# Three reorderings in a one-core mixer and expert kernel: last expert rows, mixing gates, gate pieces

## What was changed

Five things move; no operation is added or taken away.

- VectorE's row additions are left out of the last four expert steps (b = 124 to 127) and done by the loop behind them.
- SyncE waits for the attention's end and loads the mixing gates ahead of its wait for a free ring slot (the first output tile being done), no longer behind it.
- In a unit with four turned blocks the third of its gate pieces stands between the second and the third block, no longer behind the fourth.
- In a "cmp" unit it stays where it was.
- TensorE no longer waits for all eight gated blocks before its first output tile; the waits for each block (`xn_lo`) stay.

```diff
@@ SyncE
             for n in range(STREAM["w_in_2"], N_STREAM):
-                sp.wait_ge(tile_done, n - RING + 1)
-                if n - RING == STREAM["w_in_2"]:
-                    sp.wait_ge(shift, 3)
                 if n - RING == STREAM["o_nsa"]:
                     sp.wait_ge(at_out, len(UNITS))
...
                     for t in range(8):
                         sp.dma_start(GT2[:, 2 * t:2 * t + 2, :], gates_dram[2 * t:2 * t + 2, :, :].rearrange("d p t -> p d t"))\
                             .then_inc(gates_loaded[t], 16)
+                sp.wait_ge(tile_done, n - RING + 1)
+                if n - RING == STREAM["w_in_2"]:
+                    sp.wait_ge(shift, 3)
                 sp.dma_start(ring[:, n % RING, :], stream[dram_of(n), :, :]).then_inc(w_loaded[n % RING], 16)
@@ VectorE
             for b in range(4, 128):
                 for step in (product, low_up, low_act):
                     step(b)
-                if b >= 14:
+                if 14 <= b < 124:
                     look()
                     if b % 8 == 4:
                         look()
@@ TensorE, turn_probs
                 for x, (kt, tiles) in enumerate(turns(kind)):
                     chunk = CHUNKS[u] + x
+                    if x == 2:
+                        fill(1)
                     if chunk >= 2:
                         pe.wait_ge(at_copied, chunk - 1)
@@ TensorE, the loop over the units and its end
                 turn_probs(u)
-                fill(1)
+                if UNITS[u][0] == "cmp":
+                    fill(1)
             values(len(UNITS) - 2)
-            pe.wait_ge(o_ready, 8)
```

## What the kernel has to compute

```python
# first block: retrieved experts, every token picks 8 x 16 of 16384
u = jnp.take(expert_down, ei, axis=0)
act = gelu(einsum("btd,bthkd->bthk", xi, u))
vv = jnp.take(expert_up, ei, axis=0)
y = einsum("bthk,bthkd->btd", gi * act, vv)
h = rmsnorm(h + y, final_norm_w)

# second block: per head the three attentions (and eight windowed heads beside them)
p = softmax(q k^T * scale - slope * dist)      # masked
o = p v
y_a = (merge_heads(o_a) * silu(z_a)) @ w_o_nsa
y_b = (merge_heads(o_b) * silu(z_b)) @ w_o_swa
m_a, m_b = split(merge, 2)                     # projected from the block's input
y = (sigmoid(m_a) * y_a + sigmoid(m_b) * y_b) @ w_out
x = x + gate * rms_norm(y, g_post)
```

## The kernel as it stood

| what | value |
|---|---|
| median time | 2562.37 us |
| the profiled execution's own time | 2566.0 us |
| its span | 2564.2 us |
| PE busy | 2410.8 us (94%) |
| DVE busy | 1699.8 us (66%) |
| ACT busy | 1114.4 us (43%) |
| POOL busy | 901.2 us (35%) |
| chain that ended last | PE 66%, DVE 15%, DMA 8%, POOL 4%, ACT 3% |
| 1965 to 2050 us (end of the expert stage) | PE 68.84 busy of 85.00, DVE 76.39 |
| 2245 to 2450 us (attention) | PE 187.14 busy of 205.00, DVE 120.70, ACT 124.69, POOL 82.99 |
| 2450 to 2510 us (output projection) | PE 54.21 busy of 60.00 |

### One profiled run, no edit

How to read it: one execution, slowest core, us unless ns; L and a number is a source line. 1 busy time by engine, 2 the same in 40 slices (tenths; PEclk the granted TensorE clock), 3 DMA queues, 4 the chain that set the end, 5 groups by cost and what they waited for, 6 DMA issues and landing times.

```text
span 2564.2 us, 36822 instructions
## 1 busy us (share of the span) xinstructions
PE 2410.8 (94%) x12698; PEld 2013.1 (79%) x12698; DVE 1699.8 (66%) x3051; ACT 1114.4 (43%) x2046; POOL 901.2 (35%) x814
## 2 busy tenths in 40 slices
PE   7999999999999999999999999988888899999987
PEld 5888778888888887779999999866666578965666
DVE  5762245554579787786888767898888953255654
ACT  4432333333333234776666533433333443255643
POOL 4000022223200100007776675787777410134412
PEclk9999999999999999999999999999999989999998
DMA  4222211102222445997999999999999922621141
GB/s 183 92 98 90 90 58 50 49 28 86 103 99 83 139 148 204 399 381 247 354 347 327 326 379 373 347 385 388 386 388 386 346 74 98 199 74 50 59 148 41
DMA packets 190652, 519.52 MB, mean 203 GB/s; under 512 B 25824, under 2 KB 79200, under 8 KB 189632
## 3 DMA queue, kind: packets, MB, share of 16 engines
q1 hardware_dynamic: 139360, 351.95, 38.3%
q0 software_dynamic: 46560, 139.10, 15.0%
q10 hardware_dynamic: 4608, 26.92, 2.6%
HBM read 456.54 MB, written 56.62 MB: 200 GB/s over the span
## 4 chain that ended last, share of the span: by engine, by line
PE 66%; DVE 15%; DMA 8%; POOL 4%; issue 4%; ACT 3%; SPq 0%; DVEq 0%; ACTq 0%; POOLq 0%
PE ps L2111 64%; DMA work<-gate_matrix 6%; DVE work L1845 3%; POOL acts L685 2%; DVE look_lo L1704 2%; POOL work L694 1%; PE ps L2671 1%; DVE up_lo L1872 1%; DMA work<-dram_stream,acts 1%; DVE act_lo L1878 1%; DVE work L1723 1%; DVE work L1715 1%; DVE work L1867 1%; DVE work L1717 1%; POOL work L759 1%
## 5 line engine op out<-in xcount | busy, mean ns | idle before, releaser
L694 POOL DMA_INDIRECT work<-dram_stream,acts x256 | 335.9, 1312 | 413.4 <-PE ps L2111 237.9
L2111 PE MATMUL ps<-x_hi,down_hi 128*128 128x384 f32 (+1 forms) x1120 | 401.3, 358 | 4.7 <-DVE ring_lo L1697 4.7
L2111 PE MATMUL ps<-x_hi,ring_lo 128*128 128x384 f32 (+1 forms) x1136 | 400.6, 353 | 0.0
L2111 PE MATMUL ps<-x_lo,down_hi 128*128 128x384 f32 (+1 forms) x1120 | 394.6, 352 | 0.0
L1845 DVE SCALAR_TENSOR_TENSOR work<-work,acts 128x1024 f32<-128x1024 f32 x254 | 325.2, 1280 | 20.5 <-DMA work<-dram_stream,acts 15.4
L2111 PE MATMUL ps<-xn_lo,w_hi 128*128 128x512 f32 x728 | 286.2, 393 | 0.0
L2111 PE MATMUL ps<-xn_hi,w_hi 128*128 128x512 f32 x672 | 272.2, 405 | 7.7 <-ACT work L1261 4.4
L1039 ACT ACTIVATE down_hi<-ring 128x1024 fp32r<-128x1024 f32 x128 | 135.7, 1060 | 323.6 <-PE ps L2111 323.1
L2111 PE MATMUL ps<-xn_hi,ring_lo 128*128 128x512 f32 x696 | 274.8, 395 | 0.0
L2111 PE MATMUL ps<-up_hi,act_hi 128*128 128x512 f32 x512 | 216.2, 422 | 57.7 <-DVE act_lo L1878 56.9
L2111 PE MATMUL ps<-work 128*128 128x128 f32 (+7 forms) x1912 | 262.7, 305 | 5.3 <-DVE work L1597 1.6
(11 more groups left out here) (450 smaller groups left out, 4831.9 us busy)
## 6 DMA issues: line engine op xcount, KB each, us to landing
ring<-dram_stream SPq DMA_DIRECT2D x529, 512.0 KB, 5.4
hidden<-acts SPq DMA_DIRECT2D x128, 192.0 KB
gate_matrix<-work ACTq DMA_DIRECT2D x4, 4096.0 KB, 15.6
work<-hidden SPq DMA_DIRECT2D x32, 512.0 KB, 12.7
work<-gate_matrix SPq DMA_DIRECT2D x32, 512.0 KB, 15.2
look_values<-acts ACTq DMA_DIRECT2D x24, 256.0 KB, 5.7
work<-dram_stream,acts POOLq DMA_INDIRECT x256, 7.8
mix_gates<-work SPq DMA_DIRECT2D x16, 256.0 KB, 3.8
```

Of the source, the lines that this page charges most:

```text
L694: pool.indirect_dma_start(ROW[:, n % ROWS, :], None, up_rows, bass.IndirectOffsetOnAxis(ap=ROW_IDX[:, 1 - second, col:col + 1], axis=0))\
L2111: return nc.tensor.matmul(o, lhsT, rhs, start=start, stop=stop, skip_group_check=True)
```

## Expected

The prediction took TensorE to stand idle at three places for something that isn't its own work; 3.5 (expert stage) + 5 (attention) + 6 (output) = 14.5 us, so 2548 us, with a range of 2541 to 2555.

## Measured

Change in run time: -0.9%.

The changed kernel takes 2539.48 us (median of 4 runs, 2538.59 to 2542.56) against 2563.39 us before (4 runs, 2559.25 to 2564.49). The ratio is 0.991 with a 95% interval of 0.9894 to 0.9925: faster by 0.9%, and more so than forecast, 23.9 us instead of 14.5.

What follows compares the result with a forecast made beforehand.

Steps and rivals of the forecast that it cites:

- the end of the expert stage: Last expert steps: five additions leave the last low parts' path, and VectorE's idle time can be won; 3.5 us taken.
- the attention: 24 TensorE waits for ScalarE's copy of a turned block, 9.2 us in all; moved gate pieces win 5 us.
- the output stage: Idle 3.01 us before the first tile and 2.29 us before the third go; 6 us with a shorter clock dip.
- what would come back: Attention: part of the gain turns into more waiting for GpSimd's weights or a gate tile's copy; 5 of 9.2 us kept.
- gave each wait 0.4 us: Attention: a gate piece of three matmuls, about 0.7 us, covers a copy wait of 0.4 us.
- The fear that the blocks, coming later, would slow the whole loop: Attention: latency-bound loop, 24 units lose 0.7 us each, 17 us against some 9.5 won, 2570 us; slower by over 0.2%: 0.02.
- the last low parts ready 4.5 us earlier: End of the expert stage: five additions leave the path of the last low parts, ready about 4.5 us earlier.
- capped the gain at the 3.44 us: End of the expert stage: only VectorE's 3.44 us idle before adding the expert output can be won; 3.5 us taken.

## Looking back

### Why the prediction was right in direction and too small

**The direction was right.** All three places gave time. The forecast was 14.5 us (3.5 for the end of the expert stage, 5 for the attention, 6 for the output stage), and the median moved by 23.9 us, to 2539.48. The parts add up: the medians moved by 3.4 us with the row additions alone and by 14.0 us with the gate piece alone, and the output stage is 6.3 us shorter in the trace of the whole change.

**The attention was mis-sized, and this is the main cause.** In 24 of the attention's 32 units TensorE waited for ScalarE's copy of a turned block, and the change puts a piece of independent gate work (three matmuls) into that wait. The prediction counted these waits by their idle time, 9.2 us for 24, took off what would come back as other waits, and kept 5 us. With the moved gate piece alone the kernel took 2549.44 us against 2563.45, a ratio of 0.9946 (0.9929 to 0.9963), or 13.8 us; in its trace the attention became 12.8 us shorter. The step that failed is the one that gave each wait 0.4 us, the idle time of the row, as its price. From start to start the same ten transposes and four matmuls took 2.83 us with the wait and 2.13 us without it, so each wait cost 0.70 us, of which the trace shows 0.42 as idle. In the eight units with seven transposes the wait cost 0.60 us and showed 0.32. That makes 16 x 0.70 + 8 x 0.60 = 16.0 us; less the 3.9 us that came back as other waits of TensorE it is 12.1, and the attention of the whole change became 12.2 us shorter. The balance of idle time was in fact forecast almost exactly: it fell from 17.8 to 12.5 us, by 5.3. The other 7 us stood in TensorE's busy time, for the most part as the ends of matmuls that nothing overlapped. The busy row says so: 187.14 us in the attention's 205 us before, 180.30 us in 193 us after, for the same matmuls (1067 and 1069 in the rows).

The clock doesn't explain the 12.2 us: each of the two traces has one short stretch at the low clock between the first unit and the end of the last, of about the same weight (granted clock 0.72 from 2344 to 2350 us before, 0.66 from 2426 to 2431 us after). The trace of the moved piece alone has none there, so up to 1.7 us of its 12.8 (0.28 of those 6 us) may be the clock.

The Trainium skill, page "TensorE: Matmul & The Clock Gate", section "Step-by-step: what each phase is for", states this: the end of one matmul, in which its last column runs through the array, overlaps with the next one's begin, and a matmul that stands alone can't hide it. By that rule, the trace agrees in kind: the overlap that a wait destroys is 0.25 us here, with ends that the profile models.

The row of the weight loads was the better witness before the change. In the attention of the kernel before it shows (us in total, times, longest):

```profile
PEld ps L2671 <- ACT work L1307: 17.7, 39, 0.7
```

This is the idle time of TensorE's weight loads (PEld) that ended with ScalarE's copy, and it is near the 16.0 us that the waits cost. Of the changed kernel it shows:

```profile
PEld ps L2673 <- ACT work L1307: 2.9, 17, 0.4
```

That is 14.8 us less where the matmul row shows 9.2 less. Less the 3.9 us that came back as other waits of the matmul row, it makes 10.9 us, closer to the 12.2 that the stage gained than the 5.3 of the matmul row.

**That the gain hangs on the covered wait is shown.** With the piece one block later, where it covers no wait, the kernel took 2564.6 us against 2563.45 (ratio 1.0004, 0.9995 to 1.0014) and the waits for the copy were there again with 9.1 us.

**What would come back was foreseen in kind and in size.** The waits for a gate tile's copy grew by 2.8 us and those for GpSimd's weights by 1.1. The fear that the blocks, coming later, would slow the whole loop of 32 units, up to 2570 us, did not come true: the stage became shorter by what TensorE saved.

**The end of the expert stage: 3.5 us forecast, 3.8 us measured alone, with luck.** With the row additions moved alone the kernel took 2560.01 us (ratio 0.9985, 0.9976 to 0.9995). In single traces the stage gains 4.1 us with this part alone, 6.0 with the whole change and 7.7 with the whole change but the gates loaded late. The prediction had the last low parts ready 4.5 us earlier because five additions leave their path; four do (the fifth stood behind them already), and they gave 5.0 us. It then capped the gain at the 3.44 us that VectorE stood idle before its first addition of the expert output. That was right for this first addition, which gained 3.3 us. It was wrong for what follows: ScalarE's copies of TensorE's results, which the next additions and sums wait for, moved by the full 5.0 us of the last low part. In the trace with the additions moved alone VectorE met a late transfer of the expert gates and waited 2.12 us for it, so the low part gained 2.8 us there, and this is one reason why the alone run came near the forecast.

What is above the 5.0 us, 1 us in the whole change, came late in the stage, where its last products ran at a granted clock of 0.59 for 12 us before and of 0.72 after. It did not come from the clock that is easiest to see: TensorE's waits of 3.46 and 2.07 us in the expert steps were followed by a granted clock of 0.55 for 9 us, and with the waits shortened to 0.87 us it stayed at 1.00 there, but what TensorE won by this it waited for ScalarE's copies (0.8 us before, 3.3 us after). That the clock is the cause of the 1 us is argued from these rows and wasn't tested.

**The output stage: 6 us forecast, 6.3 us in the trace.** Both of TensorE's idle times, 3.01 us before the first output tile and 2.29 us before the third, fell away, and TensorE had nothing new to wait for behind them (its last wait is 1.3 us long as before, and one wait of 0.5 us where there had been two of 2.8 in all). They were two separate delays: with the gates loaded late again the second came back with 2.23 us and the first did not. That kernel took 2544.92 us, 5.4 us more than the whole change; in its profiled execution, 5.9 us longer than that of the whole change, 2.4 us of this lie in the output stage, and 3.6 us are a delay in code that is the same in both. How much the dropped wait for all gated blocks gives by itself wasn't run; with it and the late gates the output stage was 4.5 us shorter than before.

**About 3 us of the 27.4 between the two spans have no cause in the change.** At 433 us, far ahead of every line touched, the changed kernel is 3.57 us ahead in the profiled executions, with a granted clock of 0.91 before and 1.00 after from 373 us on; 2.95 us are left at 2036 us. The kernel with the moved piece alone had only 0.4 us of this at 2036 us, so it belongs to the execution. The medians, 23.9 us apart, don't need it.

### What to carry to other kernels

A short wait of TensorE between small matmuls can cost more than the idle time that its row shows: here 0.70 us for a wait of 0.42 us. Measure it from start to start over the same work, a matmul or two into what follows, and read the idle time of the weight loads beside it. So when there is independent work that has to be done anyway, put it exactly where the wait is: one block later it brought nothing. And when several engines hand over in a row, look for every idle time of the bounding engine up to the end of the stage: the output stage had two, and removing the first left the second as it was. A stretch at full clock is worth nothing if the engine then waits for another one; follow the lead to the end of the stage before you credit it.

### What the runs showed of the hardware

- A wait for a copy of 0.6 us, seen as 0.42 us of idle, cost TensorE 0.70 us: 0.25 us for the end of the transposes that nothing overlapped, and 0.03 us for a slower start behind it. Where it was seen as 0.32 us, behind four transposes, it cost 0.60 us.
- The granted clock fell to 0.55 of full speed for 9 us after idle times of 3.46 and 2.07 us between short bursts of matmuls, and stayed at 1.00 with idle times of 0.87 us in the same place. The faster stretch gained nothing by itself, as TensorE's waits for ScalarE behind it grew from 0.8 to 3.3 us.
- In the attention up to its last unit the three kernels that wait for the copies had a granted clock of 0.99, 0.98 and 0.99, and the three that cover this wait 1.00. What makes the clock fall there wasn't tested.
- In a stage that no change touched, between 380 and 430 us, the granted clock was 0.90, 1.00, 1.00, 1.00, 0.83 and 0.90 in six profiled executions, and against 1.00 the 0.90 cost 3.6 us and the 0.83 cost 5.6 us. Differences of 3 us between single executions of this kernel say nothing; the lead taken at the edges of a stage does.
